# Placing the routing work of a PEER layer between single dot batches instead of between units of four

**Profiler page.** The page is one execution under the profiler, slowest core; times in us unless marked ns, Lnnn a source line. Parts: engine busy times, 40 slices in busy tenths (PEclk is TensorE's granted clock), DMA queues, the critical chain, the costliest instruction groups (busy, mean ns, idle before and its releaser), DMA issues.

```text
span 3650.6 us, 40033 instructions
## 1 busy us (share of the span) xinstructions
PE 2061.1 (56%) x11260; PEld 1850.3 (51%) x11260; DVE 2731.9 (75%) x4078; ACT 962.8 (26%) x2057; POOL 2152.5 (59%) x1478
## 2 busy tenths in 40 slices
PE   7888620013102599998899898510023002599996
PEld 7767510013101488887788777510023002588886
DVE  3754999999997855556456656999999987765656
ACT  3544200059203600000445433100079104500000
POOL 4335877777786633443644356877777786643434
PEclk9999765555555699999899999755555555699998
DMA  6344889999997799998544455789999997899997
GB/s 205 110 139 134 328 317 376 379 365 377 376 404 282 259 377 356 370 370 321 184 151 150 130 169 178 293 357 377 374 365 373 376 377 259 286 369 366 374 373 271
DMA packets 260463, 1094.80 MB, mean 300 GB/s; under 512 B 25728, under 2 KB 26368, under 8 KB 193280
## 3 DMA queue, kind: packets, MB, share of 16 engines
q0 software_dynamic: 147456, 805.37, 57.0%
q1 hardware_dynamic: 110880, 283.15, 22.9%
q10 hardware_dynamic: 2016, 4.93, 0.4%
HBM read 1090.73 MB, written 2.10 MB: 299 GB/s over the span
## 4 chain that ended last, share of the span: by engine, by line
DVE 39%; DMA 24%; PE 15%; issue 12%; POOL 7%; ACT 2%; DVEq 1%; POOLq 0%; SPq 0%; ACTq 0%
DVE ring L1288 24%; DMA vring<-in_peer_v_dram,idxs 21%; PE ps L839 4%; PE ps L840 4%; PE ps L841 4%; POOL ring L452 4%; DVE ps L1339 2%; DMA ring<-in_peer_u_dram,idxs 2%; POOL vring L481 2%; ACT prob L628 1%; DVE topi L1230 1%; ACT w_hi L557 1%; DVE pos L1230 1%; DVE top L1227 1%; DVE best L1227 1%
## 5 line engine op out<-in xcount | busy, mean ns | idle before, releaser
L1288 DVE CUSTOM_DVE_ANT_0 ring<-ring,xt 128x2048 f32<-128x2048 f32 x512 | 1186.6, 2371 | 49.4 <-DMA ring<-in_peer_u_dram,idxs 34.1
L452 POOL DMA_INDIRECT ring<-in_peer_u_dram,idxs x512 | 967.0, 1889 | 357.4 <-DVE act L1288 176.5
L1008 PE MATMUL ps<-spread,vblk 128*128 (+1 forms) x4096 | 886.4, 380 | 1.3 <-ACT spread L720 1.3
L481 POOL DMA_INDIRECT vring<-in_peer_v_dram,idxs x512 | 495.5, 968 | 613.9 <-DVE ps L1339 506.7
L1008 PEld LDWEIGHTS ps<-spread,vblk 128*128 128x128 f32 x4096 | 779.2, 190 | 108.2 <-ACT spread L720 1.8
L429 POOL TENSOR_TENSOR w_lo<-raw,w_hi 128x512 fp32r<-128x512 f32 (+1 forms) x264 | 486.6, 1851 | 438.9 <-ACT w_hi L557 419.0
L1336 DVE SCALAR_TENSOR_TENSOR ps<-vring,act,ps 128x512 f32<-128x512 f32 x512 | 386.2, 754 | 436.2 <-DMA vring<-in_peer_v_dram,idxs 433.1
L981 PE MATMUL ps<-ident,pickf 128*128 128x128 f32 x8 | 2.8, 448 | 893.4 <-DVE act L1313 893.4
L993 PE MATMUL ps<-onehot 128*128 128x128 f32 x1024 | 239.4, 428 | 437.8 <-ACT spread L720 403.3
L839 PE MATMUL ps<-xT_hi,w_hi 128*128 128x256 f32 x1312 | 394.0, 300 | 113.7 <-POOL w_lo L429 96.0
L981 PEld LDWEIGHTS ps<-ident,pickf 128*128 128x128 f32 x8 | 1.1, 202 | 894.4 <-DVE act L1313 894.4
(11 more groups left out here) (160 smaller groups left out, 2674.4 us busy)
## 6 DMA issues: line engine op xcount, KB each, us to landing
vblk<-in_peer_v_dram SPq DMA_DIRECT2D x256, 512.0 KB, 6.6
raw<-in_b_w_qkv_dram SPq DMA_DIRECT2D x96, 512.0 KB, 3.7
raw<-in_peer_w_q_dram SPq DMA_DIRECT2D x64, 512.0 KB, 4.7
raw<-in_a_w_qkv_dram SPq DMA_DIRECT2D x40, 512.0 KB, 3.9
raw<-in_a_w_o_dram SPq DMA_DIRECT2D x32, 512.0 KB, 3.9
raw<-in_b_w_o_dram SPq DMA_DIRECT2D x32, 512.0 KB, 4.5
ring<-in_peer_u_dram,idxs POOLq DMA_INDIRECT x512, 9.1
vring<-in_peer_v_dram,idxs POOLq DMA_INDIRECT x512, 6.6
```

The costliest lines, as they stand in the source:

```text
L452: pool.indirect_dma_start(out=ring[:, r, :], out_offset=None, in_=peer_u.rearrange("l e d -> (l e) d"), in_offset=bass.IndirectOffsetOnAxi ...
L481: pool.indirect_dma_start(out=vring[:, r % VRING, :], out_offset=None, in_=peer_v.rearrange("l e (h d) -> (l e h) d", d=VG), in_offset=bas ...
L1008: last = pe.matmul(ps[:, c // 2, (c % 2) * T * P:(c % 2 + 1) * T * P], vblk[:, r, c * P:(c + 1) * P], spread[:, :, at_, :], start=first an ...
L1288: v.tensor_tensor_reduce(ring[:, r, :], ring[:, r, :], xt[:, t, :], 1.0, 0.0, ALU.mult, ALU.add, act8[:, r:r + 1]).then_inc(slot_free, 1)
```

**Old kernel.**

| | before |
|---|---|
| median of the runs | 3645.31 us |
| the profiled execution | 3652.69 us |
| its span | 3650.6 us |
| VectorE busy | 2731.9 us (75%) |
| GpSimd busy | 2152.5 us (59%) |
| the dots (L1288), 512 of them | 1186.6 us, mean 2371 ns |
| idle time of VectorE ahead of the dots | 49.4 us, 34.1 us of it ended by a landing gather |
| GpSimd idle ahead of its `peer_u` gathers (L452) | 357.4 us, 176.5 us of it ended by a dot |
| `peer_u` gather, issue to landing | 9.1 us |

**Reference program.**

```python
def chunk(xc):                                   # 128 tokens
    q = (xc @ w_q).reshape(T, P_HEADS, 2, P_HALF)
    sc = jnp.einsum('thcd,hckd->thck', q, subkeys).astype(jnp.float32)
    s_top, i_top = lax.top_k(sc, P_TOPK)         # 16 of 128, two lists per head
    cand = s_top[:, :, 0, :, None] + s_top[:, :, 1, None, :]
    cand_idx = i_top[:, :, 0, :, None] * N_KEYS + i_top[:, :, 1, None, :]
    best, pos = lax.top_k(cand, P_TOPK)          # 16 of 256
    experts = jnp.take_along_axis(cand_idx, pos, axis=-1)
    g = jax.nn.softmax(best, axis=-1).reshape(T, P_HEADS * P_TOPK)
    ue = u[e]                                    # gathered rows of 2048 floats
    ve = v[e]
    act = jax.nn.gelu(jnp.einsum('ted,td->te', ue, xc), approximate=False)
    return jnp.einsum('te,ted->td', g * act, ve)
```

**Patch.**

`route` gets an argument `parts`: part 0 is the upper eight of the four lists of 128, part 1 the lower eight and the sums, part 2 the two lists of 256 and the gates, part 3 the row numbers. Unit 2 is routed in unit 0 (parts 0, 1, and 2 with 3, behind batches 1, 2 and 3). For the units from 1 on, the loop over batches is written out, and part u of unit n+2 follows batch u of unit n. The weighing of tile 0 (`weigh`) now comes behind the routing of unit 5 instead of ahead of it, and the wait for `pickT_done` in `route` goes from units 5 to 7 to units 6 and 7.

```diff
-            def top16(n, vals, out_v, out_i):
-
-                for half in range(2):
...
+            def top8(n, vals, out_v, out_i, half):
+
+                eight = slice(8 * half, 8 * half + 8)
+                for j in range(n):
+                    last = v.max(out_v[:, j, eight], vals[:, j, :])
+                step(last)
...
+            def route(l, n, heads=range(2), parts=range(4)):
...
+                if 0 in parts:
+                    v.wait_ge(rt_moved, len(UNITS) * l + T * j + t + 1)
+                    top8(2 * H, scores, top_, topi_, 0)
+                if 1 in parts:
+                    top8(2 * H, scores, top_, topi_, 1)
+                    v.tensor_copy(topf_, topi_)
...
+                if 2 in parts:
+                    for half in range(2):
+                        top8(H, cand_, best_, pos_[:, 0, :].rearrange("p (h k) -> p h k", h=H), half)
...
+                if 3 not in parts:
+                    return
...
-                if t and j:
+                if n >= PH // 2 + 2:
...
                     if b == 0:
                         route(l, 1)
-                route(l, 2)
+                    else:
+                        route(l, 2, parts=((0,), (1,), (2, 3))[b - 1])
...
                 for n, (j, t) in enumerate(UNITS[1:], 1):
-                    with v.Fori(0, UB // 2) as it:
-                        for half in range(2):
-                            dot_batch(t, 2 * TOPK * j + half * RING, b0 + n * UB + half, it, 2)
+                    for u in range(UB):
+                        dot_batch(t, 2 * TOPK * j + u * RING, b0 + n * UB + u)
+                        if n + 2 < len(UNITS):
+                            route(l, n + 2, parts=(u,))
                     if j == PH // 2 - 1:
                         weigh(l, t)
-                    if n + 2 < len(UNITS):
-                        route(l, n + 2)
```

More of the change, by code:

```diff
@@ L1220, in unit_rest @@
                                 oT_hi[at_].bitcast(F32), ALU.subtract).then_inc(ot_rest, 1)
-            def top16(n, vals, out_v, out_i):
-                for half in range(2):
-                    eight = slice(8 * half, 8 * half + 8)
+            def top8(n, vals, out_v, out_i, half):
[3 more added lines that the diff above has]
+                step(last)
+                for j in range(n):
+                    last = v.max_index(out_i[:, j, eight], out_v[:, j, eight], vals[:, j, :])
+                step(last)
+                if half == 0:
                     for j in range(n):
-                        last = v.max(out_v[:, j, eight], vals[:, j, :])
+                        last = v.match_replace(vals[:, j, :], out_v[:, j, eight], vals[:, j, :], LOWEST)
                     step(last)
[L1229 to L1237, removed]
+            def route(l, n, heads=range(2), parts=range(4)):
                 j, t = UNITS[n]
                 H, h0 = len(heads), heads[0]
-                scores = sc[:, j, t, 2 * NKEYS * h0:2 * NKEYS * (h0 + H)]
+                scores = sc[:, j, t, 2 * NKEYS * h0:2 * NKEYS * (h0 + H)].rearrange("p (c k) -> p c k", k=NKEYS)
                 top_, topi_, topf_ = top[:, 0:2 * H], topi[:, 0:2 * H], topf[:, 0:2 * H]
@@ L1245, in route @@
                 hot_, key_ = hot[:, 0:H * TOPK], key[:, :, 0:H * TOPK]
[L1246 to L1254, removed]
-                at_ = slice(TOPK * (2 * j + h0), TOPK * (2 * j + h0 + H))
-                v.tensor_tensor(gate[:, t, at_].rearrange("p (h k) -> p h k", h=H), best_,
-                                best_[:, :, 0:1].broadcast_to([P, H, TOPK]), ALU.subtract).then_inc(gate_sub, 1)
+                at_ = slice(TOPK * (2 * j + h0), TOPK * (2 * j + h0 + H))
+                if 0 in parts:
[4 more added lines that the diff above has]
+                    v.tensor_copy(topf_, topi_)
+                    halves = top_.rearrange("p (h c) k -> p h c k", c=2)
+                    step(v.tensor_tensor(cand_.rearrange("p h (i j) -> p h i j", j=TOPK),
+                                         halves[:, :, 0, :].unsqueeze(3).broadcast_to([P, H, TOPK, TOPK]),
+                                         halves[:, :, 1, :].unsqueeze(2).broadcast_to([P, H, TOPK, TOPK]), ALU.add))
+                if 2 in parts:
+                    for half in range(2):
+                        top8(H, cand_, best_, pos_[:, 0, :].rearrange("p (h k) -> p h k", h=H), half)
+                    v.tensor_tensor(gate[:, t, at_].rearrange("p (h k) -> p h k", h=H), best_,
+                                    best_[:, :, 0:1].broadcast_to([P, H, TOPK]), ALU.subtract).then_inc(gate_sub, 1)
+                if 3 not in parts:
+                    return
                 v.tensor_scalar(pos_[:, 1, :], pos_[:, 0, :], 4, None, ALU.logical_shift_right)
```

**Estimate beforehand.** VectorE was taken to set the pace where the change acts. Unit 0's 12 us plus 5 us left from loop returns (5), registers (8) and passages (8 lost) gave 17 us saved: 3628 us, 8 times in 10 between 3613 and 3642.

**Outcome.** The kernel now needs 0.91% less time.

The changed kernel takes 3615.41 us (median of 4 runs, 3610.18 to 3620.68) against 3646.15 us (median of 4 runs of the kernel before): a ratio of 0.9909, 95% interval 0.989 to 0.9928. By the ratio that is 33 us less, 26 to 40 by the interval (the two medians are 30.7 us apart). The whole change, timed again later, gave 0.9887 (0.987 to 0.9905), 41 us. So the kernel is faster, as forecast, but by about twice the 17 us of the forecast.

What follows compares the result with a forecast made beforehand.

Steps and rivals of the forecast that it cites:

- What sets the pace: Where the change acts, VectorE dots and routes without a pause and rows wait; units 6 and 7 stay as they are.
- Unit 0: Last batch of unit 0: parts 0 and 1 of unit 2's routing, 6.2 us, fill a 6.7 us wait; 12 us saved in all.
- the landings stay where they are: Unit 0's last batch: its late rows land when they did before, while routing moved ahead fills the wait; about 6 us per layer.
- The loops: Written-out batches: returns save 0.34 us 14 times, some 5 us; waits and addresses without a register 8 us over 56 batches.
- The passages: Between routing and dots: 40 extra passages cost about 0.2 us each, 8 us lost.
- Spreading the routing: Steady part: spreading the routing can't speed it up by feeding VectorE better, since gathering alone is quicker; no gain counted.
- The way to a slower kernel: Written-out code fetched late while DMA is full: 1 us stall ahead of each of 56 batches, about 3684 us; slower 0.09.

**Why the prediction was right in its direction and too small.**

The forecast was 3628 us, 17 us less than before. The median of the changed kernel, 3615.41 us, lies inside the range of 3613 to 3642, but the gain by the ratio to the kernel before, 0.9909, is 33 us and takes 3645 us to 3612, just outside; timed again it was 41 us. Two steps failed: the passages between routing and dots were put at 8 us lost and cost nothing, and in unit 0 the rows, taken as landing when they did before, landed earlier. The main cause of the outcome is two gains of equal size that add up: with only unit 0 changed the kernel took 0.9955 of the time before (16 us), with only the loops of units 1 to 7 written out 0.9956 (16 us), and with both, but each later unit still routed in one block, 0.9914 (31 us), of 0.9909 for the whole change.

**What sets the pace.** The forecast said that VectorE does, except in units 6 and 7, which would stay as they are. In unit 2 VectorE is busy for 86.9 of 89.2 us before and 86.7 of 87.5 after. Units 6 and 7 took 318.2 us in both layers together before and 312.8 and 319.1 in two traces after, which is the spread of that stretch. That step was right. But the margin is small: with batches back to back eight gathers took 20.24 us and eight dots 18.03, so VectorE sets the pace only as long as the ring fills during routing.

**Unit 0.** The forecast was that two parts of routing, 6.2 us, would fill the 6.7 us for which the last batch waited for rows, while the landings stayed where they were: 12 us in both layers. Work moved ahead of the late rows was indeed what paid, but the gain was 17.4 us (15.9 to 17.4 in five traces of kernels with this unit 0). Per layer 6.5 us are the parts taken from behind the last batch (16.13 less 9.65 us). They did not both fill that wait: part 0, 3.1 us, passed while GpSimd split weights, and shortened a dot that had been stretched by the split from 7.42 to 4.30 us. Part 1 stood in the wait of 3.12 us. The step that failed is "the landings stay where they are": counted from the first dot, the last batch also ends 2.1 us sooner in layer 0 and 2.4 in layer 1. In layer 0 GpSimd's first gather instruction behind the weight split took 1.33 us while VectorE was just leaving its routing, where it had taken 2.83 us beside a dot, and a later one 1.90 us where it had taken 2.96; the last of the batch started 2.4 us sooner. And the dot that had been stretched to 5.57 us by that split is 2.29 us long; a small cast of the routing is stretched in its place. That it is the place that pays was shown by moving the whole routing block, uncut, ahead of that batch in the kernel before: unit 0 was then 19.2 us shorter, 5.5 us came back in units 1 to 5, 4.9 of them in unit 1, whose fourth batch waited for rows, and the kernel took 0.996 of the time (15 us).

**The loops.** Forecast: 5 us for the returns and 8 for addresses and waits that need a register, 13 in all. With the loops alone written out units 1 to 5 took 11.6 us less, and the kernel 16 us (interval 10 to 22). Right in size: 0.11 us per batch for the copy, 0.13 for a passage inside the loop, 0.35 for the return and 0.45 at the routing block make 1.5 us per unit, less what the fourth batch then waits for rows. The forecast counted units 6 and 7 in, though it had said that they would stay as they are; what they gained (318.2 to 315.7 us) is within their spread.

**The passages.** Forecast: 40 further passages between routing and dots at 0.2 us each, 8 us lost. This is the step that failed most. The count is 34 (40 parts in place of 10 blocks in units 1 to 5, and two more pieces per layer in unit 0), and the price is nothing. In unit 2, the block and three plain passages take 15.79 + 3 x 0.21 = 16.42 us, the four parts with all their passages 3.33 + 2.99 + 4.54 + 5.39 = 16.25 us. A dot right behind a copy starts 0.21 us after it, since it waits for the copy; a part of routing, which doesn't need it, starts 0.08 us after the copy's start, and by its end the copy is long done. So in units 1 to 5 the term is 1.7 us gained (ten units of 0.17) instead of 8 lost.

**Spreading the routing.** The forecast said that it can't speed up the steady part by feeding VectorE better. True of the kernel before, where the trace lists 0.5 us of waits for rows in units 1 to 5 of both layers, but not of the changed one. Once the loops are gone, four batches in a row outrun the gathers: the fourth took up to 19.3 us in place of 17.82. With parts between the batches none was longer than 17.83. Parts in place of blocks are worth 5.8 to 6.3 us in units 1 to 5, of which 1.7 are the passages and the rest such waits. In the kernel's time this isn't resolved: two kernels that differ in it, and in where the weighing of tile 0 stands, gave 3615.80 and 3617.72 us.

**The way to a slower kernel**, code fetched too late once it is written out, does not show. The written-out batches take 17.82 us each, the first of a unit too, and the two instruction queues moved 113 packets in place of 111.

**The sum.** The change saved 17.4 us in unit 0, where 12 were forecast, and 18.2 us in units 1 to 5, where 5 were forecast for the loops and passages of all later units. Of the 18.2 us 11.6 come with the loops written out and 6.6 with parts in place of blocks. Units 6 and 7 and the rest of the kernel add nothing that can be told from their spread: the rest, some 2160 us, varied between 2148 and 2168 over eight traces, and that is enough for the difference between 33 and 41 us.

**What to carry to other kernels.**

Work that needs no data from a queue is best placed ahead of the instruction that waits for late data, not behind it; whether it stood there in one piece or in parts made no difference here over units 0 to 5 (1158.4 and 1157.6 us), but leave the ring time to fill before the next long stretch without a break, since the price appears only some batches later.

A short step inserted between two dependent instructions may cost nothing, because it hides the wait between them: count a passage by what the second instruction waits for, not by the gap seen without the step.

When VectorE sets the pace, look at 0.1 to 0.5 us per loop pass as well: over 56 batches the loop's return and its register addresses and waits were worth as much as all that was gained in unit 0, 16 us each.

**What the runs showed that was not expected.**

A gather instruction of GpSimd took 0.94 us while VectorE routed and about 1.9 us, up to 2.96, beside VectorE's dots, and its copy of eight numbers 0.2 us against 1.4. With more of both falling into routing, GpSimd's busy time fell by 60.7 us for the same work, 23.4 of them in the gathers: in unit 2 from 65.0 to 59.5 us.

A long instruction can be a blocked one. A cast of 128x64 numbers took 4.59 us and a dot of 2.3 us 7.42 us, both beside GpSimd's weight split, a subtraction with two inputs, while VectorE's searches for indices (0.28 us) weren't touched by it.

The stretch from the first dot of unit 1 to that of unit 6 repeated to 0.01 us in layer 0 for the same code (439.73 and 439.72 us). The whole span did not: 3613.4 and 3618.5 us.
